# NSA and banded attention jobs that take two heads of both key groups instead of four heads of one

### What is the reference?

```python
# branch B, and the window part of A: q (B,S,8,64), k/v (B,S,2,64)
qb = q.reshape(B, nq, Q_BLOCK, HKV, G, dh)                       # HKV = 2, G = 4
s = jnp.einsum('bnqkgd,bnckd->bnkgqc', qb, kband) * (dh ** -0.5)
s = s - slopes_kg[None, None, :, :, None, None] * dist[None, :, None, None, :, :]
s = jnp.where(mask, s, NEG)
p = softmax(s)                                                   # B: one learned sink per head is appended
o = jnp.einsum('bnkgqc,bnckd->bnqkgd', p, vband)
# branch A: three softmaxes per head, over 8 compressed keys, the selected blocks and a window of 512;
# with 512 tokens the selection holds every causal block
o = g[..., 0:1] * o_c + g[..., 1:2] * o_s + g[..., 2:3] * o_w
# branch C: differential, 4 heads with two score maps each, 128-wide values
w = a[:, :, 0] - lam * a[:, :, 1]
```

### What does the change do?

A job of the kinds slc, win, cmp and swa now holds heads 2a and 2a+1 of both key groups instead of four heads of one group. Its score products are issued in the order of units 0, 2, 1, 3, so that consecutive ones read opposite halves of the partitions. Each value turn becomes two products of 256 columns, one per key group, whose outputs go to partitions 0 to 63 and 64 to 127 of bank 6. The eviction then reads 128 partitions x 256 instead of 64 x 512. Slopes, sinks and gates are indexed accordingly. The differential jobs stay as they are.

```diff
--- before.py
+++ after.py
@@ -51,8 +51,10 @@
 BIG = 2 * SLOT
 
 
-JOBS = [(kind, g, i) for i in range(NT) for g in range(2) for kind in ("slc", "win", "cmp")]
-JOBS += [("swa", g, i) for i in range(NT) for g in range(2)]
+
+
+JOBS = [(kind, a, i) for i in range(NT) for a in range(2) for kind in ("slc", "win", "cmp")]
+JOBS += [("swa", a, i) for i in range(NT) for a in range(2)]
 JOBS += [("dif", g, i) for i in range(NT) for g in range(2)]
 NJ = len(JOBS)
 
@@ -67,6 +69,11 @@
 
 def blocks_of(kind, i):
     return 1 if kind == "cmp" else keys_of(kind, i)[1] // P
+
+
+def unit_order(kind):
+
+    return (0, 1, 2, 3) if kind == "dif" else (0, 2, 1, 3)
 
 
 def turns_of(kind, i):
@@ -422,13 +429,17 @@
                 r, hd = j % 2, 2 * g + j // 2
                 rows = slice(DH * r, DH * r + DH)
                 return qc[rows, hd, tq], kd[rows, hd, 0:n]
-            rows = slice(DH * g, DH * g + DH)
-            q = (qb if kind == "swa" else qa)[rows, j, tq]
+            rows = slice(DH * (j // 2), DH * (j // 2) + DH)
+            q = (qb if kind == "swa" else qa)[rows, 2 * g + j % 2, tq]
             k = {"slc": ks, "win": kw, "swa": kb, "cmp": kcmp}[kind]
             return q, k[rows, lo * P:lo * P + n]
 
         def slope_of(kind, g, j):
-            return 2.0 ** (-2.0 * (2 * g + j // 2 + 1)) if kind == "dif" else 2.0 ** -(4 * g + j + 1)
+            return 2.0 ** (-2.0 * (2 * g + j // 2 + 1)) if kind == "dif" else 2.0 ** -(4 * (j // 2) + 2 * g + j % 2 + 1)
+
+        def by_group(cols, a):
+
+            return cols.rearrange("p (g j) -> p g j", g=2)[:, :, 2 * a:2 * a + 2]
 
         def distances(kind, i, n):
             if kind == "cmp":
@@ -846,13 +857,12 @@
                 if CLOSES[s] and part:
                     kind, g, i = JOBS[s]
                     act.wait_ge(pv_done, TURN0[s + 1])
-                    rows = slice(DH * g, DH * g + DH)
                     if kind == "dif":
                         act.activation(odn[:, i, 256 * g:256 * g + 256], bank[6][:, 0:256], ACT.Copy).then_inc(o_out, 1)
                     else:
                         dst = ob if kind == "swa" else oa
-                        act.activation(dst[rows, :, i * P:(i + 1) * P],
-                                       bank[6][rows, :].rearrange("p (j t) -> p j t", j=4),
+                        act.activation(dst[:, 2 * g:2 * g + 2, i * P:(i + 1) * P],
+                                       bank[6][:, 0:2 * P].rearrange("p (j t) -> p j t", j=2),
                                        ACT.Copy).then_inc(o_out, 1)
 
             for s in range(NJ + 1):
@@ -1090,9 +1100,10 @@
                 if kind == "cmp":
                     dve.memset(rows[:, :, NBLK:P], 0.0)
                 if kind == "swa":
-                    dve.tensor_copy(rows[:, :, n:n + 1], sinks[:, 4 * g:4 * g + 4].unsqueeze(2))
-                for j in range(4):
-                    dve.wait_ge(scored, 4 * s + j + 1)
+                    dve.tensor_copy(rows[:, :, n:n + 1].rearrange("p (g j) o -> p g (j o)", g=2),
+                                    by_group(sinks, g))
+                for nth, j in enumerate(unit_order(kind)):
+                    dve.wait_ge(scored, 4 * s + nth + 1)
                     last = dve.scalar_tensor_tensor(rows[:, j, 0:n], distances(kind, i, n),
                                                     -slope_of(kind, g, j), bank[j][:, 0:n],
                                                     ALU.mult, ALU.add)
@@ -1118,8 +1129,9 @@
                 link(dve.reciprocal(f, e))
                 if kind in ("slc", "win", "cmp"):
                     br = ("cmp", "slc", "win").index(kind)
-                    gates = ga[:, i, 12 * g + br:12 * g + br + 10:3]
-                    link(dve.tensor_tensor(f, f, gates, ALU.mult))
+                    gates = by_group(ga[:, i, br:br + 22:3], g)
+                    f2 = f.rearrange("p (g j) -> p g j", g=2)
+                    link(dve.tensor_tensor(f2, f2, gates, ALU.mult))
                 if kind == "dif":
                     link(dve.tensor_tensor(f, f, lamv, ALU.mult))
                     for hh in range(2):
@@ -1620,9 +1632,9 @@
                 kind, g, i = JOBS[s]
                 n = keys_of(kind, i)[1]
                 pe.wait_ge(group_out, need_group(kind))
-                for j in range(4):
+                for j in unit_order(kind):
                     if s >= 1:
-                        pe.wait_ge(biased, 4 * (s - 1) + j + 1)
+                        pe.wait_ge(biased, 4 * (s - 1) + unit_order(JOBS[s - 1][0]).index(j) + 1)
                     q, k = unit_operands(kind, g, i, j)
                     mm(bank[j][:, 0:n], q, k, start=True, stop=True).then_inc(scored, 1)
 
@@ -1650,17 +1662,19 @@
                     pe.wait_ge(turned_out, n + 1)
                     if first_of_out and a == 0 and OUT0[s] >= 1:
                         pe.wait_ge(o_out, OUT0[s])
-                    rows = slice(DH * g, DH * g + DH)
                     if kind == "dif":
                         hd = 2 * g + a
                         for q in range(nb):
                             last = mm(bank[6][:, P * a:P * a + P], PT[:, n % 4, q * P:(q + 1) * P],
                                       vd[:, q, P * hd:P * hd + P], start=(q == 0), stop=(q == nb - 1))
                     else:
-                        v = {"slc": lambda: vs[:, a, rows], "win": lambda: vw[:, a, rows],
-                             "swa": lambda: vb[:, lo + a, rows], "cmp": lambda: vcmp[:, rows]}[kind]()
-                        last = mm(bank[6][rows, :], v, PT[:, n % 4, :], start=first_of_out and a == 0,
-                                  stop=CLOSES[s] and a == turns - 1)
+                        v = {"slc": lambda: vs[:, a, :], "win": lambda: vw[:, a, :],
+                             "swa": lambda: vb[:, lo + a, :], "cmp": lambda: vcmp}[kind]()
+                        for kv in range(2):
+                            rows = slice(DH * kv, DH * kv + DH)
+                            last = mm(bank[6][rows, 0:2 * P], v[:, rows],
+                                      PT[:, n % 4, 2 * P * kv:2 * P * kv + 2 * P],
+                                      start=first_of_out and a == 0, stop=CLOSES[s] and a == turns - 1)
                     last.then_inc(pv_done, 1)
 
                 turns = turns_of(kind, i)
```

### What does the profiler show before the change?

One profiled execution on the slowest core, in us unless ns is written; L12 is line 12 of the kernel. 1 busy time (PEld: TensorE's weight loads), 2 busy tenths in 40 slices (PEclk: granted clock), 3 DMA queues, 4 the chain that ended last, 5 costly groups with the idle time before them and its releaser, 6 DMA issues. The chain is left out here.

```text
span 1549.0 us, 18545 instructions
## 1 busy us (share of the span) xinstructions
PE 1467.5 (95%) x6328; PEld 1005.5 (65%) x6328; DVE 897.7 (58%) x1670; ACT 686.5 (44%) x1040; POOL 319.6 (21%) x200
## 2 busy tenths in 40 slices
PE   7999999999999799999999999999999999999955
PEld 6587767656767557774446777767666766676622
DVE  3123445544546458545867666676666766666528
ACT  3234444444456634021014566655665556556400
POOL 1000000000000000000012444444344443443253
PEclk9999999999999999979999999999999999999978
DMA  9411121212220454461316999999999999999466
GB/s 311 133 55 55 55 79 31 69 49 81 83 75 28 100 172 172 148 241 45 149 56 244 363 365 363 357 359 357 360 357 350 360 359 345 349 350 354 164 236 268
DMA packets 103982, 327.12 MB, mean 211 GB/s; under 512 B 15792, under 2 KB 55280, under 8 KB 79344
## 3 DMA queue, kind: packets, MB, share of 16 engines
q1 hardware_dynamic: 79568, 269.37, 48.9%
q0 software_dynamic: 22848, 56.66, 10.1%
q10 hardware_dynamic: 1504, 0.30, 0.1%
HBM read 313.69 MB, written 37.75 MB: 227 GB/s over the span
## 5 line engine op out<-in xcount | busy, mean ns | idle before, releaser
L1290 DVE TENSOR_TENSOR halves<-floats,halves 128x4096 fp32r<-128x4096 f32 x64 | 283.2, 4425 | 152.4 <-ACT halves L942 152.4
L686 POOL DMA_INDIRECT y_rows<-floats,small x64 | 203.2, 3175 | 376.0 <-ACT floats L976 356.7
L1917 PE MATMUL bank<-floats,floats 128*128 128x512 f32 x512 | 233.3, 598 | 6.6 <-DMA floats<-in_exp_w_down_dram 2.3
L1893 PE MATMUL bank<-halves,halves 128*128 128x512 f32 x512 | 231.8, 453 | 3.1 <-DVE halves L1392 1.7
L942 ACT ACTIVATE halves<-floats 128x4096 fp32r<-128x4096 f32 x64 | 231.7, 3621 | 0.0
L1556 PE MATMUL bank<-halves,halves 128*128 128x512 f32 (+3 forms) x552 | 206.9, 375 | 3.6 <-DVE halves L1049 1.4
L1558 PE MATMUL bank<-halves,halves 128*128 128x512 f32 (+3 forms) x552 | 202.1, 366 | 0.0
L1895 PE MATMUL bank<-halves,halves 128*128 128x512 f32 x512 | 201.9, 394 | 0.0
L1557 PE MATMUL bank<-halves,halves 128*128 128x512 f32 (+3 forms) x552 | 201.8, 366 | 0.0
L1894 PE MATMUL bank<-halves,halves 128*128 128x512 f32 x512 | 199.6, 390 | 0.0
L1917 PEld LDWEIGHTS bank<-floats,floats 128*128 128x128 f32 x512 | 92.2, 190 | 103.5 <-issue 97.6
(11 more groups left out here) (253 smaller groups left out, 2014.0 us busy)
## 6 DMA issues: line engine op xcount, KB each, us to landing
floats<-in_exp_w_gate_dram SPq DMA_DIRECT2D x64, 1024.0 KB, 7.8
floats<-in_exp_w_up_dram SPq DMA_DIRECT2D x64, 1024.0 KB, 16.0
floats<-in_exp_w_down_dram SPq DMA_DIRECT2D x64, 1024.0 KB, 16.4
floats<-in_w_in_dram SPq DMA_DIRECT2D x24, 1024.0 KB, 5.5
floats<-in_nsa_w_k_dram SPq DMA_DIRECT2D x4, 1024.0 KB, 13.5
floats<-in_nsa_w_v_dram SPq DMA_DIRECT2D x4, 1024.0 KB, 10.3
gate_rows<-floats POOLq DMA_DIRECT2D x16, 256.0 KB, 3.6
floats<-gate_rows SPq DMA_DIRECT2D x4, 1024.0 KB, 24.1
```

Source lines behind the costliest of these rows:

```text
L686: pool.indirect_dma_start(y_dram, bass.IndirectOffsetOnAxis(ap=idyr[0:CAP, r:r + 1], axis=0), y[0:CAP, r % 2, :], None, bounds_check=last_ ...
L1290: dve.tensor_tensor(gu_lower(r), gu_raw(r), gu_upper(r), ALU.subtract).then_inc(e_lower, 1)
L1893: mm(dst, xgh[:, r % 2, k, :], wh[:, :, k, :], start=(k == 0), stop=False)
L1917: last = mm(bank[5 + half][:, :], hT[:, r % 2, k, :], dn[:, k, 512 * half:512 * half + 512], start=(k == 0), stop=(k == NF - 1))
```

### What were the times without the change?

| | |
|---|---|
| median of 3 runs | 1549.11 us (1539.23 to 1553.18) |
| span of the profiled execution | 1549.0 us |
| TensorE busy | 1467.5 us (95%) |
| VectorE busy | 897.7 us (58%) |
| ScalarE busy | 686.5 us (44%) |
| attention jobs | from about 107 to 530 us of the span |
| score products, L1627 | x320 records, 192 of them 53.0 us busy |
| value products, L1662 | x124 records, 54.0 + 8.6 us busy |

### Did it help?

Faster: a run takes 2.7% less time than it did.

The changed kernel took 1502.28 us (median of 4 runs, 1496.54 to 1507.65) against 1547.72 us for the kernel before (4 runs). The ratio is 0.973, with a 95% interval of 0.969 to 0.976: 45 us or 2.7% faster. The forecast was 1523 us, and its range ended at 1508.

The account below looks back on a forecast made before the run. The prediction took TensorE to bound the attention stage; from 1549 us it subtracted 15 us for scores and 12 us for values, giving about 1523 us, 8 in 10 between 1508 and 1540.

Parts of the forecast that it names:

- TensorE bounds the attention stage, and what leaves its queue comes off the end: Attention stage: TensorE is busy 78.80 of 80 us, so work removed shortens the stage, unless the softmax chain takes over.
- everything behind the attention move forward rigidly: After attention: all later work shifts earlier unchanged, as branch weights load into slots that the last projections free.
- Score products of 256 keys and more save 21 us: Attention scores: alternating array halves saves 6.8, 5.2 and 9 us at 512, 384 and 256 keys, 21 us together.
- The 8-key job shows a floor of 1.05 us: Attention scores: a small job cannot go below 1.05 us, which leaves about nothing to save at 128 keys.
- The softmax chain keeps 6 of the 21 us: Attention scores: VectorE's bias passes and ACT's eviction hold back part of the gain, so 15 of 21 us arrive.
- Two passes of one half lie next to each other: Attention value products: this and transposes between turns halve the full overlap of 0.43 us to 0.2 a turn, 12 us in all.
- The rival, that column halves don't overlap and two more weight loads a turn cost 12 us: Attention value products: no overlap, loads of 0.19 us a pair lengthen turns; with most score gain lost, about 1557 us.
- the softmax chain eat all but some 4 us of the scores' gain: Attention scores, in the no-gain case: the chain, already ending PE's waits, leaves only some 4 us of the gain.

### Why the prediction missed by 21 us, though its direction held

The main cause of the result is overlap inside TensorE's array. Score products read opposite halves of its rows, and value products write opposite halves of its columns, so two run in little more than the time of one. With the row overlap alone taken away (all score products on the lower half, which leaves out the scores of key group 1) the span times the mean granted clock rose from 1469.6 to 1490.0 us; with the column overlap alone taken away, to 1492.9 us (1525.87 us as timed); with both, to 1515.3 us, the kernel before having 1515.8, and as timed 1549.41 us, a ratio of 1.000 to it. The new grouping, the smaller products and the other eviction bring nothing by themselves.

- **TensorE bounds the attention stage, and what leaves its queue comes off the end: right.** From the first score product to the first branch product the stage shrank by 46.9 us, the profiled span by 46.5. The prediction also had everything behind the attention move forward rigidly: that stretch took 1015.2 us against 1012.4, and the same instructions took between 1000.7 and 1015.2 us in the profiles of the other runs, so it moved forward as forecast within what profiles can show.
- **Score products of 256 keys and more save 21 us: right.** Forecast were 6.8, 5.2 and 9 us for 512, 384 and 256 keys, measured 6.85, 5.1 and 8.5. The differential jobs, which already took both halves, were a sound yardstick: 1.99 us for four products of 512 keys, and the changed jobs take the same.
- **"The 8-key job shows a floor of 1.05 us", so nothing is saved at 8 and 128 keys: wrong, 6 us missed.** The 8-key job went from 1.05 to 0.61 us, that of 128 keys from 1.16 to 0.72. On one half the eight records of such a job start 0.11 us apart, each with its weight load of 0.19 us; on opposite halves they start in pairs, the pairs 0.11 us apart. Whether the weight load or the product sets this pace was not tested, but it holds for each half by itself. With all scores on the lower half the 8-key job took 1.05 us again. The two widths gave 3.6 and 2.7 us. A floor read from products that all lie on one half says nothing for products on two.
- **The softmax chain keeps 6 of the 21 us: right in kind, oversized.** With the change the waits of the value products for ScalarE's eviction grew from 1.1 to 5.0 us, 3.9 us instead of 6. With the score overlap taken away they fell to 1.0, so it is the faster scores that run into the chain. With the value overlap taken away they stayed at 5.1.
- **"Two passes of one half lie next to each other", so a value turn (the products with one block of 128 keys) saves 0.2 us, 12 us in all: the main miss, 11.5 us.** Values saved 23.5 us over 62 turns, 0.38 us a turn, close to the full overlap of 0.43 that the prediction named and then halved. The two passes of one product do stand next to each other in the program, but they don't hold back the product on the other half. In the first 0.2 us of a turn the changed kernel's trace shows:

```profile
L1675 PEld LDWEIGHTS bank<-floats,small x4: 133/134/136, 347.0 to 347.0; 128*64 128x64 f32 x4
L1675 PE MATMUL bank<-floats,small x2: 430/430/430, 347.0 to 347.0; 128*64 128x256 f32 x2
```

  All four weight loads and two passes have started within the same tenth of a us. The two passes of one product start 0.27 us apart there, so these two belong to the two products. The Trainium skill says in "TensorEngine Tiling (Array Packing)", section "Key Properties", that different tiles can load weights and multiply in parallel; the trace agrees, for rows and for columns.
- **The rival, that column halves don't overlap and two more weight loads a turn cost 12 us: refuted.** The column overlap is worth 23.3 us. With four loads a turn but both products on one half, the values took 59.9 us, where the kernel before with two loads took 59.6, so the loads hide behind the products. The same forecast had the softmax chain eat all but some 4 us of the scores' gain; it took back 3.9 us of 26.7.

The sum: 11.5 us from the values, 6.2 from the floor and 2.1 from the chain make 20 of the 21 us between the 1523 us forecast and the 1502.28 measured. The forecast's own terms, 1549 - 15 - 12, give 1522 us.

### What carries over to other kernels?

Where products fill only 64 rows or 64 columns and TensorE is the bound, count one piece of work per half: the time is that of the fuller half, weight loads and small products included. Put work for both halves into the same job; the order within a job of four made no difference that can be told from the scatter (1505.68 us with the products of one half issued next to each other, against 1502.28, where the spans times the mean granted clock differ by 1.2 us). Read the price of overlap from a place in the same trace that already has it, and don't halve it for passes that stand next to each other in the program.

### What did the runs show of the hardware that was not expected?

Products on different halves do not start in program order. With four score products of a job issued lower, lower, upper, upper and the upper ones half as wide, the third started together with the first, and all four passes of the third and fourth had started before the second product, which waited for its half, began. With equal widths that order cost TensorE nothing: 1.99 us for four products of 512 keys. The Trainium skill says in "TensorE: Matmul & The Clock Gate", section "The mechanism", that products start and end strictly in program order, "no reordering"; for the starts this trace shows otherwise (the third product started at 310.64 us, the second at 311.58), and the measurement decides.

What consumers wait on does keep program order. In that job the third product was over by 311.33 us, as the profile models its end, but the semaphore that counts finished products rose at 311.76 us, behind the first product's end at 311.74, and then at 312.62, 312.66 and 312.70, behind the second's end at 312.60. With four equal products of 512 keys issued lower, lower, upper, upper it rose 1.14, 2.00, 2.04 and 2.08 us after the first start; issued lower, upper, lower, upper, 1.14, 1.18, 2.00 and 2.04 us. So the count of a product came only after that product's end in all these orders, and what the order costs its consumer is a later count: VectorE's four passes over such a job took 2.67 us against 2.48.

Small products that alternate halves cost little more than half: the 64 records of the 8-key jobs keep TensorE busy for 4.9 us, 0.077 us each, against 8.4 us, 0.13 each, when all lie on one half.

The granted clock moves a run of one kernel by about 15 us: the kernel before took 1538.74 us at a mean clock of 0.986 and 1553.24 at 0.977, and span times clock was 1515.5 and 1515.8 us. Differences of that size between medians of a few runs are to be read with the clock beside them.
